# Second layer of a transformer kernel: values first, queries and keys of four heads at a time from rounded halves

## The diff under test

The second layer takes the form of the fourth. All values are projected first, from eight pieces of weights split into a rounded part and a rest, into one buffer. Queries and keys then come four heads at a time. The columns of the weights are reordered so that one tile of 128 partitions holds the first 32 dimensions of four heads and a second tile the last 32. The rotation is then elementwise between two tiles, the sum of squares is a product with ones in bands of 32, and scores are summed over two products that contract over 32 rows. The sink path, which padded this layer's softmax with a very low value, is dropped here. The normalised activations are split into two parts as in the other stick-breaking layers, and the first pieces of weights are split during the feed-forward stage ahead. A few semaphores are merged.

```diff
--- before.py
+++ after.py
...
+SPLIT = ("sb", "moba")
...
+        four_sq = const[:, CONST["cd"][0]:CONST["cd"][0] + 2 * T]
+        four_rinv = (rinv[:, :], c_wide[:, :, :].rearrange("p k c -> p (k c)"))
+        four_norm, four_sin = vv[:, :, :].rearrange("p c n -> p (c n)"), wf[:, :, :].rearrange("p a n -> p (a n)")
+        four_heads = (qk[:, :], gact[2][:, :, :].rearrange("p a n -> p (a n)"))
+        FOURS = PAIRS // 2
...
-                    def sf_pair(step, r, first=False, last=False):
-                        j = step + RING * r + base
-                        n = n0 + step
-                        if not last:
-                            wait_chunk(pe, n, r)
-                            w = chunk3(n, 3 * P)
-                            project(bank[0][:, 0:T], w, 0, hT, x0 if first else None)
-                        if not first:
-
-                            pe.wait_ge(sf["qr_ready"], j)
-                            for (a, b), tokens, keys in (((P, TRI), slice(P, T), slice(T, 2 * T)), ((0, P), slice(0, P), slice(T, T + P))):
-                                for h in range(2):
-                                    hp = slice(64 * h, 64 * h + 64)
-                                    m = mm(bank[4 + h][:, a:b], qr[hp, tokens], qr[hp, keys], start=True, stop=True)
-                            m.then_inc(sf["scores"], 1)
-                        if last:
-                            group_rows(group_of(i, 3), "pairs")
-                        if not last:
-                            project(bank[0][:, T:2 * T], w, P, hT).then_inc(sf["qk_proj"], 1)
-                            pe.wait_ge(sf["v_ready"], j)
-                            v2 = bank[1][:, 0:T].rearrange("p (t n) -> p t n", t=TT)
-                            rows(v2, w, 2 * P, P, hT, 0, 1)
-
-                            pe.wait_ge(sf["raw"], 2 * j + 2)
-                            mm(bank[2][:, :], cst("headones"), xsq[:, 0:2, :], start=True, stop=True).then_inc(sf["ssum"], 1)
-                            rows(v2, w, 2 * P, P, hT, 1, 2).then_inc(used[n % RING], 1)
-                        if not first:
-                            pe.wait_ge(sf["p_ready"], j)
+                    def moba_project(g, x, f):
+
+                        p = V_PIECES + 4 * g + 2 * x + f
+                        hi = piece_hi[p % 3].rearrange("p (k n) -> p k n", k=KT)
+                        lo = part["w_piece"](piece_chunk(i, p), p % 4).rearrange("p (k n) -> p k n", k=KT)
+                        pe.wait_ge(attn_lo, piece_splits(i) + p + 1)
+                        if f == 0 and g > 0:
+                            pe.wait_ge(sf["qn_ready"], 4 * (g - 1) + 2 * x + 2)
+                        elif f == 0 and x == 1:
+                            pe.wait_ge(sk["v_ready"], 4 * split_before(i) + 2)
+                        for k in range(KT):
+                            m = split_product(bank[x][:, f * T:(f + 1) * T], (hi[:, k, :], lo[:, k, :]),
+                                              (part["xsq"][:, k, :], part["hT"][:, k, :]), k == 0, k == KT - 1)
+                        m.then_inc(piece_used if p % 4 < 3 else used[piece_chunk(i, p) % RING], 1)
+
+                    def moba_square_sum(g, x):
+
+                        pe.wait_ge(sf["squared"], 2 * g + x + 1)
+                        for f in range(2):
+                            m = mm(bank[2][:, x * T:(x + 1) * T], cst("bandones"), four_sq[:, f * T:(f + 1) * T], start=f == 0, stop=f == 1)
+                        m.then_inc(sf["ssum"], 1)
+
+                    def moba_scores(g):
+
+                        pe.wait_ge(sf["qr_ready"], 2 * g + 2)
+                        if g == 0:
+                            pe.wait_ge(sk["v_ready"], 4 * (split_before(i) + 1))
+                            pe.wait_ge(ada_taken, group_of(i, 2) + 1)
+                        for (a, b), tokens, n in (((P, TRI), P, T), ((0, P), 0, P)):
+                            for f in range(2):
+                                for h in range(4):
+                                    hp = slice(32 * h, 32 * h + 32)
+                                    m = mm(bank[4 + h][:, a:b], four_heads[0][hp, f * T + tokens:f * T + tokens + P], four_heads[1][hp, f * T:f * T + n],
+                                           start=f == 0, stop=f == 1)
+                                    if (a, f) == (0, 1) and h % 2:
+                                        m.then_inc(sf["scores"], 1)
+
+                    def moba_turn(j):
+
+                        pe.wait_ge(sf["p_ready"], j + 1)
+                        for h in range(2):
+                            c = j % 2 * 2 + h
+                            for at in range(0, TRI, P):
+                                m = nc.tensor.transpose(bank[4 + c][:, at:at + P], prob_l[:, c, at:at + P], cst("ident"))
+                        m.then_inc(sf["t_done"], 1)
+
+                    def moba_output(j):
+
+                        pe.wait_ge(sf["pt_act"], j + 1)
+                        if j > 0:
+                            pe.wait_ge(o_low, PAIRS * i + j)
+                        for kt in range(TT):
+                            (a, b), (c, d) = tri(kt)
                             for h in range(2):
-                                for c in range(3):
-                                    m = nc.tensor.transpose(bank[6 + h][:, c * P:(c + 1) * P], prob_l[:, h, c * P:(c + 1) * P], cst("ident"))
-                            m.then_inc(sf["t_done"], 1)
-                        if not last:
-                            pe.wait_ge(sf["qn_ready"], 2 * j + 2)
-                            mm(bank[2][:, :], cst("rot"), qn[:, :], start=True, stop=True).then_inc(sf["rot"], 1)
-                        if not first and not last:
-                            sf_output(j)
+                                m = mm(bank[3][64 * h:64 * h + 64, a:b], vv_all[:, kt, P * j + 64 * h:P * j + 64 * h + 64], probT_l[:, h, c:d],
+                                       start=kt == 0, stop=kt == TT - 1, skip_group_check=True)
+                        m.then_inc(sf["o_done"], 1)
+
+                    def moba():
+                        for c in range(2):
+                            sb_values(c)
+                        for f in range(2):
+                            moba_project(0, 0, f)
+                        for g in range(FOURS):
+                            moba_project(g, 1, 0)
+                            moba_square_sum(g, 0)
+                            moba_project(g, 1, 1)
+                            if g > 0:
+                                moba_turn(2 * g - 2)
+                            else:
+                                moba_project(1, 0, 0)
+                            moba_square_sum(g, 1)
+                            if 0 < g < FOURS - 1:
+                                moba_project(g + 1, 0, 0)
+                            if g > 0:
+                                moba_output(2 * g - 2)
+                                moba_turn(2 * g - 1)
+                            if g < FOURS - 1:
+                                moba_project(g + 1, 0, 1)
+                            if g > 0:
+                                moba_output(2 * g - 1)
+                            moba_scores(g)
+                        group_rows(group_of(i, 3), "pairs", 0, 2)
+                        moba_turn(PAIRS - 2)
+                        group_rows(group_of(i, 3), "pairs", 2)
+                        moba_output(PAIRS - 2)
+                        moba_turn(PAIRS - 1)
 
...
+                def moba_square(g, x):
+
+                    wait_piece_used(act, i, V_PIECES + 4 * g + 2 * x + 1)
+                    A(four_sq, bank[x][:, :], ACT.Square).then_inc(sf["squared"], 1)
+
+                def moba_inverse(g, x):
+
+                    act.wait_ge(sf["ssum"], 2 * g + x + 1)
+                    A(four_rinv[x], bank[2][:, x * T:(x + 1) * T], ACT.Ln, scale=1.0 / HD, bias=cst("eps")).then_inc(sf["ln"], 1)
+                    act.wait_ge(sf["ln"], 2 * g + x + 1)
+                    A(four_rinv[x], four_rinv[x], ACT.Exp, scale=-0.5).then_inc(sf["rinv"], 1)
+
+                def moba_exp(j):
+
+                    r = j % 2
+                    act.wait_ge(sf["m_ready"], j + 1)
+                    for h in range(2):
+                        for q, cols in enumerate((slice(0, P), slice(P, TRI))):
+                            c = 2 * h + q
+                            m = A(prob_l[:, 2 * r + h, cols], soft_l[:, 2 * r + h, cols], ACT.Exp, bias=stat[:, 4 * r + 1, c:c + 1],
+                                  accum_out=stat[:, 4 * r + 2, c:c + 1])
+                    m.then_inc(sf["e_ready"], 1)
+
+                def moba_taken(j):
+
+                    act.wait_ge(sf["t_done"], j + 1)
+                    for h in range(2):
+                        m = copy(probT_l[:, h, 0:TRI], bank[4 + j % 2 * 2 + h][:, 0:TRI])
+                    m.then_inc(sf["pt_act"], 1)
+
+                def moba_high(j):
+
+                    act.wait_ge(sf["o_done"], j + 1)
```

(230 more changed lines are left out.)

108 lines of the change are left out of this document (31 added, 77 removed).

## The computation

```python
q, k, v = jnp.split(h @ w_in, 3, axis=-1)
q, k, v = split_heads(q, N_HEADS), split_heads(k, N_HEADS), split_heads(v, N_HEADS)
q = apply_rope(rms_norm_2(q, qk_gain[0]), cos, sin)
k = apply_rope(rms_norm_2(k, qk_gain[1]), cos, sin)
...
s_own = jnp.einsum('bhqd,bhkd->bhqk', qc, k_own).astype(jnp.float32) * scale
s_own = jnp.where(own_pos[None, :] <= q_pos[:, None], s_own, -jnp.inf)
p = jax.nn.softmax(logits, axis=-1).astype(v.dtype)
...
return merge_heads(o) @ w_out

def apply_rope(x, cos, sin):
    x1, x2 = jnp.split(x, 2, axis=-1)
    return jnp.concatenate([x1 * cos - x2 * sin, x2 * cos + x1 * sin], axis=-1)
```

## The kernel as it stood

| | |
|---|---|
| time, median of three | 2063.39 us |
| time of the profiled execution | 2064.15 us |
| its span in the profile | 2062.4 us |
| TensorE (PE) busy | 1869.0 us, 91% |
| VectorE (DVE) busy | 942.2 us, 46% |
| ScalarE (ACT) busy | 718.8 us, 35% |
| granted clock of TensorE | 0.976 of full |

### One profiled run, no edit

One profiled execution on the slowest core, in us unless ns is written; L12 is line 12 of the kernel. 1 busy time (PEld: TensorE's weight loads), 2 busy tenths in 40 slices (PEclk: granted clock), 3 DMA queues, 4 the chain that ended last, 5 costly groups with the idle time before them and its releaser, 6 DMA issues.

```text
span 2062.4 us, 38140 instructions
## 1 busy us (share of the span) xinstructions
PE 1869.0 (91%) x16470; PEld 1591.4 (77%) x16470; DVE 942.2 (46%) x1648; ACT 718.8 (35%) x1236; POOL 72.7 (4%) x131
## 2 busy tenths in 40 slices
PE   6999976777667799999999999999999999999998
PEld 4788743444344488999987799998689998989998
DVE  0233311100110476665644565664865656655453
ACT  2111200000000345543532354354553444654343
POOL 0200000000000000100000010000010000000000
PEclk9999999989998999999999999999999999999999
DMA  9557899999999966754763484476285467334443
GB/s 393 199 223 298 319 428 428 427 427 427 428 428 428 424 239 252 316 188 154 291 256 111 149 340 172 173 289 278 89 337 189 177 266 312 130 117 164 169 148 133
DMA packets 42477, 552.43 MB, mean 268 GB/s; under 512 B 6528, under 2 KB 6912, under 8 KB 7040
## 3 DMA queue, kind: packets, MB, share of 16 engines
q1 hardware_dynamic: 33696, 454.17, 55.8%
q0 software_dynamic: 8672, 96.67, 11.4%
HBM read 549.58 MB, written 1.05 MB: 267 GB/s over the span
## 4 chain that ended last, share of the span: by engine, by line
PE 66%; DMA 24%; DVE 6%; ACT 3%; issue 1%; SPq 0%; DVEq 0%; ACTq 0%
PE bank L565 44%; DMA ada_ring<-in_moe_side 19%; PE bank L550 5%; PE bank L623 3%; PE bank L559 2%; PE bank L840 2%; DMA ada_ring<-in_ada 2%; DMA ring<-in_down 1%; PE bank L599 1%; PE bank L1083 1%; DMA ring<-in_ada_head 1%; PE bank L981 1%; ACT work L1494 1%; PE bank L994 1%; PE bank L972 1%
## 5 line engine op out<-in xcount | busy, mean ns | idle before, releaser
L565 PE MATMUL bank<-xsq_parts,ring_parts 128*128 128x256 f32 x1664 | 472.0, 284 | 0.0
L565 PEld LDWEIGHTS bank<-xsq_parts,ring_parts 128*128 128x128 f32 x1664 | 320.4, 193 | 0.0
L565 PE MATMUL bank<-xsq_parts,mixT_parts 128*128 128x256 f32 x704 | 199.2, 283 | 0.0
L565 PE MATMUL bank<-hT_parts,mixT_parts 128*128 128x256 f32 x704 | 199.2, 283 | 0.0
L1237 ACT CAST mixT_parts<-ring 128x1024 fp32r<-128x1024 f32 (+1 forms) x152 | 147.3, 999 | 106.1 <-PE bank L565 89.0
L565 PE MATMUL bank<-xsq_parts,xn_parts 128*128 128x256 f32 x640 | 181.1, 283 | 0.0
L565 PE MATMUL bank<-hT_parts,xn_parts 128*128 128x256 f32 x640 | 181.1, 283 | 0.0
L1926 DVE TENSOR_TENSOR mixT<-mixT,bank 128x128 f32<-128x128 f32 x32 | 9.2, 287 | 340.9 <-ACT mixT L1378 340.9
L565 PEld LDWEIGHTS bank<-xsq_parts,mixT_parts 128*128 128x128 f32 x704 | 135.2, 192 | 0.0
L565 PEld LDWEIGHTS bank<-hT_parts,mixT_parts 128*128 128x128 f32 x704 | 135.2, 192 | 0.0
L1237 ACT CAST xn_parts<-ring 128x1024 fp32r<-128x1024 f32 x96 | 100.0, 1050 | 96.6 <-PE bank L565 94.8
(11 more groups left out here) (360 smaller groups left out, 4099.9 us busy)
## 6 DMA issues: line engine op xcount, KB each, us to landing
ring<-in_moe SPq DMA_DIRECT2D x48, 2048.0 KB, 27.2
ada_ring<-in_moe_side SPq DMA_DIRECT2D x48, 2048.0 KB, 26.0
ada_ring<-in_ada POOLq DMA_DIRECT2D x45, 2048.0 KB, 13.7
ring<-in_gu SPq DMA_DIRECT2D x44, 2048.0 KB, 8.3
ring<-in_down SPq DMA_DIRECT2D x32, 1408.0 KB, 6.1
ring<-in_na SPq DMA_DIRECT2D x12, 2048.0 KB, 10.6
ring<-in_out SPq DMA_DIRECT2D x10, 2048.0 KB, 8.4
ring<-in_qk SPq DMA_DIRECT2D x8, 2048.0 KB, 10.0
```

Source lines behind the costliest of these rows:

```text
L565: m = mm(dst, w[a], x[b], start=start and (a, b) == (0, 0), stop=stop and a == 1, skip_group_check=shared)
```

## Forecast, written ahead of the run

The prediction took TensorE to limit the second layer's attention, with VectorE near balance after the change. Its turns summed to a 123 us stage, 14 less; about 1 us lost at the start; forecast 2050 us, range 2041 to 2058.

## Timing with the edit

Change in run time: -1.2%.

The changed kernel takes 2036.88 us (median of four, 2036.29 to 2040.88) against 2062.70 us for the kernel before (median of four, 2061.63 to 2064.64): a ratio of 0.9876, 95% interval 0.9864 to 0.9888, or 25.8 us less. The profiled execution took 2040.88 us, with a span of 2038.9 us. The forecast of 2050 us, 2041 to 2058, had the direction and half of the size.

What follows compares the result with a forecast made beforehand.

Steps and rivals of the forecast that it cites:

- TensorE's limit: Second layer's attention stage: TensorE is the limit, covered 131.37 of 136.97 us, though part of that is waiting in serial chains.
- what rounding saves: Values, queries and keys: fp32 costs 58 plus 28 us, rounded three-term products 47 plus 22 us, 17 us less.
- the scores doubled: Scores contracting over 32 rows in two steps need twice the columns: 0.88 to 1.76 us a pair, 7 us more.
- TensorE's sum: TensorE's total work in the second layer's attention stage falls by 19 us to about 110 us.
- the waiting of the last turn: Last four heads, with no next projection: engines wait 6 us for each other, against 1 to 2 us in each turn.
- The sum: Attention stage added up as 28 + 19 + 21.5 + 21.5 + 20.5 + 12 = 123 us, 14 less than before.
- a tail of 12: End of the attention stage, after the last turn: about 12 us.
- the added elementwise work: VectorE gains 24 subtractions of 1.14 us, 27 us, plus the rotation; 19 us of VectorE against 20 of TensorE per four heads.
- The slow case: VectorE's fixed-order chain needs 26 us per four heads: stage 140 us, kernel 2067 us; slower given chance 0.03.

Runs made afterwards that it cites:

- fp32 products, no parts made: Changed kernel with one fp32 product per three-term product in the second layer's values, queries and keys, and casts and subtractions cut to 4 columns; 2047.51 us.

## Looking back

### Why the kernel became faster by twice what was predicted

**The cause.** The change took work off TensorE in a stage that TensorE limited, the second layer's attention from its first projection to its output projection. The kernel went from 2062.70 to 2036.88 us (medians). In the two profiled executions, whose spans differ by 23.5 us, the stage fell from 136.97 to 113.09 us while its start moved 0.5 us back: 23.4 us. Before, TensorE was covered for 131.4 of 137.0 us; the change took 27.8 us of that out and let 3.9 us more waiting in. Two parts share the gain. The first is the rounded products: with fp32 products in their place, and all else as changed, the stage is 11.4 us longer than in a second trace of the changed kernel (126.14 against 114.70, both with the same short spell of lower clock in the tail) and the kernel takes 2047.2 us. The rest, 10.8 us of stage at fp32 prices, is the new arrangement. Its largest term by the traces is the rotation product, 9.0 us of TensorE before and gone after; the scores fell by 1.0 us. The groups of instructions in the stage (busy us, mean ns), rotation and scores before, then scores after:

```profile
L1062 PE MATMUL bank<-qn,const_sb 128*128 128x512 f32 x16 | 9.0, 645 | 0.6 <-DVE qn L2094 0.6
L1041 PE MATMUL bank<-qr 64*128 64x256 f32 (+1 forms) x64 | 7.4, 349 | 0.5 <-DVE qr L2107 0.5
```

```profile
L1058 PE MATMUL bank<-gact,qk 32*128 32x256 f32 (+1 forms) x128 | 6.4, 335 | 1.9 <-DVE gact L2151 1.9
```

How the 10.8 us divide among the terms of the arrangement is not shown: no run changed the rotation in the old arrangement, and none changed the dropped sink path alone.

**Right: TensorE's limit, and what rounding saves.** The prediction set 17 us less TensorE work for values, queries and keys. With the fp32 products put back TensorE was covered 14.7 us more. The difference goes with the fp32 price: 0.456 us a product came from a tile of eight that took 3.65 us right behind the scores; other tiles of eight took 3.45 us, 0.431 each. The rounded price held: values 22.3 us, a tile 2.82.

**Wrong: the scores doubled.** The prediction reasoned that contracting over 32 rows in two steps means twice the columns and so twice the time, hence 3.5 us for four heads, 7 us more over the stage. They take 1.59 us. The columns did double, but they lie on four bands of 32 rows where they had lain on two of 64, and products on different bands run together. One band has 768 columns for four heads, before as after. With both products of one head in a row in the program the scores took 1.71 us, and there too the products began on four bands together. TensorE's sum was put at about 110 us (131.4 less 19 is 112) and came to 103.6. Of the 8.8 us between 112.4 and 103.6 this step has 7.6, four times the difference of 3.5 and 1.59.

**Wrong: the waiting of the last turn.** The sum was built turn by turn, a turn being the work from the end of one four heads' scores to the end of the next. To the end of the first scores it had 47 us, measured 44.0; then 21.5, 21.5 and 20.5, measured 19.6, 19.9 and 14.9; then a tail of 12, measured 14.6. The first stretch and each turn hold the scores once, 1.9 us too dear; that leaves 1.1 us of the miss in the first stretch open. It is about all of the miss in the two middle turns, where TensorE waited 1.3 and 1.5 us and the prediction had 1 to 2. The last turn is the largest miss, 5.6 us: 1.9 are the scores, and 3.7 are its waiting for VectorE, put at 6 us and measured at 2.3. The last turn has no subtraction for a further piece of weights, and from its first maxima to its last rotation it took VectorE 12.9 us. The tail was too short by 2.6 us: TensorE waits 2.1 us in it, while VectorE forms the maxima of both pairs ahead of the first scaling. The terms give 9.4 us net, from 122.5 to 113.1. That is the sum as it was made; how much of the 7.6 us of scores would really have shown in the time was not measured, and in the middle turns added TensorE work showed by a quarter to a half. The further 3.7 us between the forecast of 2050 and 2036.88 lie outside these terms: 1.1 us of it behind the stage, the rest not followed up.

**Right in the middle turns: the added elementwise work.** VectorE's 24 subtractions were priced rightly, 1.14 us each on the chain, and counted as a load that makes the engines wait 1 to 2 us a turn. With fp32 products, cutting them and the 24 casts away changed nothing (2047.5 against 2047.2 us). In the changed kernel the rotation on VectorE costs little: without it, 14 us of VectorE's work less, the last scores came 3.6 us earlier (2033.7 us). And TensorE work in place of the removed rotation product, 6.5 us more covered, brought the last scores 3.7 us later (2040.6 us). So in the changed kernel the move of the rotation from TensorE to VectorE nets about nothing. That it was worth more while TensorE alone was the limit is argued and not shown.

**The slow case.** The prediction's way to a slower kernel was turns of 26 us, set by VectorE. It was never near: VectorE was at work for 17.6 and 17.8 us in middle turns of 19.6 and 19.9.

### What to carry to other kernels

Where products use few rows, count the columns of one band of rows and not of all: here they doubled over twice the bands, and the time did not grow. Where one engine covers a stage to 96%, most of the work removed from it shows, here 23.9 us of 27.8. Once two engines are near balance, add and remove in small runs, since in the middle turns here either engine's microsecond was worth a half or less. Sum a pipeline turn by turn, and give the last turn its own list of work.

### What the runs showed of the hardware

Fp32 products on different bands of rows run together, also where the program has two products of one band in a row. Over 128 rows a product with 256 columns took 0.431 us. The scores of four heads over 32 rows are 16 products with 3072 columns in all, four products and 768 columns to a band. One band alone would take 1.29 us at the price of 128 rows, and all 16 products one behind the other 5.2 us, both estimates from the 0.431. They took 1.52 us from the first start to the next line's start in turn over four bands, and 1.64 us with both products of a head in a row. If the products had to begin in the order of the program, and each waited for the one before it on its band, the second order would take five such steps for the wide products and five of half the length for the narrow, an estimate of 3.2 us. In the trace its records began four at a time, 0.22 us apart, two records to a product, as in the first order, and the last records of the second and the fourth head began 0.03 us apart. The Trainium skill, page "TensorE: Matmul & The Clock Gate", Part 3 on packing small matmuls and the table of advice behind it, says that a single product over 32 rows takes as long as one over 128 and that the gain comes from products on different bands of rows running together. The traces of both orders agree with it: twice 0.22 us is 0.43 a product, and four ran at a time. What the engine does inside was not looked into.

The granted clock can fall after a short wait. Behind the last scores TensorE waits about 2 us. Of seven traces of this arrangement, five show a clock of about 0.5 of full behind that wait, that is 1.2 instead of 2.4 GHz, for some 3 us; in one (fp32 products, no parts made) it fell a little earlier, at the last scores, behind a wait of 1.2 us; and in one it stays at 1.00 after the same wait. In four of the five the 32 records of modulation that follow took 3.3 to 3.5 us instead of 1.9, a cost of about 1.5 us. The Trainium skill, page "TensorE: Matmul & The Clock Gate", Part 1, describes a gate that activity opens, which goes with a fall behind a wait; why it fell in one trace and not in another of the same kernel stays open.
